# Splitting the embedding-gate weights in three chunks instead of loading stored halves, and storing the halves in the third

## The chip, the cores and the metric

One NeuronCore of one Trainium2 chip runs the whole program; the other cores are idle. Five engines work side by side, each on its own instruction queue in program order: TensorE (PE, matrix products into PSUM), VectorE (DVE), ScalarE (ACT), GpSimd (POOL) and SyncE (SP, which here issues nearly all the transfers between HBM and the on-chip memory SBUF). They meet only through semaphores. The metric is the device time of one execution in microseconds (us), the median of several runs.

## The reference, cut to what matters

One layer of a decoder on 2048 prompt tokens and 64 sample tokens, model width 1024, everything in fp32:

```
z   = rmsnorm(x) @ w_in                          # 18 column blocks of 128
mix = [gated linear attention | window attention] (z)
h   = x + rmsnorm(mix @ w_out)
f   = rmsnorm(h);  f = (silu(f @ w_gate) * (f @ w_up)) @ w_down
h   = h + rmsnorm(f)
h   = h + sigmoid(h @ w_ple_gate) * (p @ w_ple_proj)     # the embedding phase
```

## The kernel before

**Chunks and phases.** The tokens are worked through in four chunks, numbered 0 to 3 in the code: 512 columns each, and 576 in chunk 3, which also carries the sample tokens. Each chunk passes the phases z, out, ffn and ple (ple is the embedding phase: two units of `w_ple_proj`, called proj, and eight of `w_ple_gate`, called ple). `PHASES` (line 101) interleaves them: z0, z1, out0, z2, ffn0, out1, ple0, z3, ffn1, out2, ple1, ffn2, out3, ple2, ffn3, ple3.

**Units and split products.** The weights lie in HBM as 102 units of 128 x 1024 fp32 (512 KB). fp32 accuracy is kept by splitting: `wh` is the weight rounded to the format fp32r, `wl` the rest, and the activations are split the same way (`bh`/`bl`, `dh`/`dl`). A unit is 24 products on TensorE: `wh` by the large and the small half of the activations, and `wl` by the large half. The 408 uses of units are numbered in order (`UNITS`); out2 is 230 to 237, ple0 136 to 145, ple1 238 to 247, ple2 322 to 331, ffn2 begins at 248 and ffn3 at 332.

**How a unit's weights arrive.** A unit marked in `RAW` (line 188) is loaded once as `w_raw` (512 KB) and split on the chip: ACT writes `wh` (line 1142), DVE then writes `wl` (line 1522). Both halves are stored to HBM (`whd`, `wld`, lines 807 and 809). Any other use loads the two stored halves (lines 800 and 801, 2 x 512 KB). Before the change the units of z0, out0, ffn0 and ple0 are `RAW`: every weight is split at its first use and loaded as halves at the three later ones.

**Buffers.** There are slots 0 and 1 for (`wh`, `wl`), and a slot 2 that lies over the two `w_raw` buffers, so it can only be used where no split is near (line 203: slots 0 and 1 alone if a unit from one before to four after is `RAW`). A slot may be rewritten when its last unit's products are done, and, if that unit was stored, when the store has landed (`w_out`, lines 794 and 1141).

**The order around the change.** Every engine walks the same list of parts, two to a unit. In each part it does what it has of: the eviction of a finished product (`evict`), the split of the *next* unit (line 1505 on ACT, line 1893 on DVE), and the steps that `BESIDE` hangs on the part (norms, squares, splits of activations). So on DVE and ACT a weight split stands in the queue ahead of the norm steps of its part. In an embedding phase these are: in parts 0 to 3 the square sum, mean and root of norm M of the chunk; in parts 4 to 7 its application (lines 1605 and 1612); from part 6 or 8 the squares of a next norm (lines 1220 and 1574: X3 in ple0, F2 in ple1, F3 in ple2), in part 10 the halving of their sum (lines 1226 and 1580), in part 11 its mean, which is a product on PE (line 2017), in parts 14 to 17 its application and the split into `bh`/`bl`. PE takes that mean in its own order, at the end of the phase's sixth unit, and starts the seventh behind it. ACT and DVE also evict: `pjb` is the evicted proj product (line 1173), `ta` the evicted gate product (line 1178), `tb` and `mixF` the product with the gate (lines 1554 and 1556). Two PSUM accumulators alternate, so PE starts a unit only when the last but one is evicted.

**SP's queue** holds, part by part: the weight loads, the weight stores, the outputs, the residual and activation loads. A raw load waits until DVE has split the last unit from the same `w_raw` buffer; whatever stands behind it waits too.

Of the kernel before, what the change touches and what calls it, by code (L numbers as in the profile page):

```python
# [131 lines left out]
UNITS, FIRST, BOUNDS = [], {}, {}  # L132
# [4 lines left out]
NU = len(UNITS)  # L137
# [12 lines left out]
def done(n):  # L150

    return G0[n + 1]
# [8 lines left out]
PART0 = [0]  # L161
# [12 lines left out]
for _n, _u in enumerate(UNITS):  # L174
# [5 lines left out]
    if _u.kind == "u":  # L180
# [4 lines left out]
        LATE[PART0[_n + 1 + _wait]].append((_u.c, _f))  # L185


RAW = [any(FIRST[ph] <= _n < BOUNDS[ph][1] for ph in (("z", 0), ("out", 0), ("ffn", 0), ("ple", 0)))
       for _n in range(NU)]
def _u_kind(n):  # L190
    return UNITS[n].kind, UNITS[n].c
# [7 lines left out]
SLOT, BEFORE, COUNT = [], [], []  # L199
_last = {0: None, 1: None, 2: None}  # L200
for _n in range(NU):
# [4 lines left out]
    BEFORE.append(_last[_s])  # L206
    _last[_s] = _n
RAW_IN = [sum(1 for _m in range(_n + 1) if RAW[_m] and SLOT[_m] == SLOT[_n]) for _n in range(NU)]
STORES = RAW_IN
CACHED_IN = [sum(1 for _m in range(_n + 1) if not RAW[_m] and SLOT[_m] == SLOT[_n]) for _n in range(NU)]  # L210
FIRST_USE = {}
for _n, _u in enumerate(UNITS):
    FIRST_USE.setdefault(_u.w, _n)

LOADS = [[] for _ in range(NU)]
for _n in range(2, NU):
# [185 lines left out]
def build(nc, A, O):  # L402
    ctx = ExitStack()
    with ctx:
# [87 lines left out]
        ph = put("R", 2 * n_ + 2 * PT * 4, "ph", [P, KP, PT], f32r)  # L492
# [239 lines left out]
        for c in range(CHUNKS):  # L732
            for j in range(N_Z):
                before = val[j % 4]
# [41 lines left out]
        def _(sp):  # L776

            def load_weights(n):

                s, before = SLOT[n], BEFORE[n]  # L780
                if RAW[n]:
                    prev = [m for m in range(n) if RAW[m] and SLOT[m] == s]
                    third = [m for m in range(n) if SLOT[m] == 2]
                    if prev:

                        sp.wait_ge(w_lod, RAW_NO[prev[-1]] + 1)
                    if third:
                        sp.wait_ge(gd, done(third[-1]))
                    sp.dma_start(w_raw[s][:], A["w"][UNITS[n].w, :, :]).then_inc(w_in[s], 16)
                    return  # L790
                if before is not None:
                    sp.wait_ge(gd, done(before))
                    if RAW[before]:
                        sp.wait_ge(w_out[s], 32 * STORES[before])
                if s == 2:
                    split = [m for m in range(n) if RAW[m]][-1]
                    sp.wait_ge(w_lod, RAW_NO[split] + 1)
                first = FIRST_USE[UNITS[n].w]
                sp.wait_ge(w_out[SLOT[first]], 32 * STORES[first])
                sp.dma_start(wh[s][:].bitcast(f32), whd[UNITS[n].w, :, :]).then_inc(w_large[s], 16)  # L800
                sp.dma_start(wl[s][:].bitcast(f32), wld[UNITS[n].w, :, :]).then_inc(w_small[s], 16)
# [194 lines left out]
            for n in range(NU + 1):  # L996
                for p in range(PART0[n], PART0[n + 1] if n < NU else NPART + 1):
                    if n < NU and p == PART0[n]:
                        for m in LOADS[n]:
                            load_weights(m)  # L1000
                    if n + 1 < NU and p == PART0[n] + 1 and RAW[n + 1]:
                        store_weights(n + 1)
                    for e in EVICT[p]:
                        evict(*e)
                    for s in BESIDE[p]:
                        step(*s)
# [117 lines left out]
        def _(act):  # L1124
# [9 lines left out]
            def split(n):  # L1134

                s, before = SLOT[n], BEFORE[n]
                act.wait_ge(w_in[s], 16 * RAW_IN[n])
                if before is not None:
                    act.wait_ge(gd, done(before))
                    if RAW[before]:  # L1140
                        act.wait_ge(w_out[s], 32 * STORES[before])
                A_(wh[s][:], w_raw[s][:], ACT.Copy).then_inc(w_hi, 1)  # L1142

# [1296 lines left out]
```

## Time and profile before

| | |
|---|---|
| median of 3 runs | 2751.39 us (2748.86 to 2751.85) |
| the profiled execution | 2749.02 us |
| its span from the first to the last instruction | 2747.2 us |
| PE busy (products) | 2683.4 us, 98% |
| DVE, ACT, POOL busy | 1237.5 us (45%), 855.9 us (31%), 197.7 us (7%) |
| chain that ended last | PE 89%, DVE 5%, ACT 2%, DMA 2% |
| mean granted TensorE clock | 0.993 of 2.4 GHz |
| moved by DMA | 579.83 MB, mean 211 GB/s |

Times in the rows below are us from the start of the span. The three embedding phases that the change touches run from 946.2 to 1017.4 (ple0), 1613.17 to 1672.23 (ple1) and 2188.61 to 2247.89 (ple2). A busy PE is read with care: products are pipelined, so a product row is longer (some 0.39 us at 512 columns) than the distance from one to the next (some 0.23 us); where PE stands still its row begins with an idle time in brackets and what ended it.

### The profile page before, as it was taken

The page shows a single profiled execution, that of the slowest core. Times are in us where ns is not written, and L with a number is a line of the kernel's source. Part 1 is how long each engine was busy: PE and PEld are TensorE (multiplying, and loading weights), DVE is VectorE, ACT ScalarE, POOL GpSimd, SP SyncE. Part 2 cuts the span into 40 slices and gives each one's busy share as a digit, 9 for nine tenths or more (in the row PEclk, how much of TensorE's full clock was granted, in tenths as well). Part 3 has the DMA queues.
Part 4 walks back from the last instruction along what each step waited for, and adds up shares of the span by engine and source line. Part 5 has one row for each costly group of instructions (what it writes and reads, how often), then busy time and mean ns, then how long its engine had stood idle before and what let it go on. Part 6 is the DMA issues. An engine that isn't in the chain of part 4 may idle for free.

```text
span 2747.2 us, 38826 instructions
## 1 busy us (share of the span) xinstructions
PE 2683.4 (98%) x15360; PEld 2247.7 (82%) x15360; DVE 1237.5 (45%) x2161; ACT 855.9 (31%) x1698; POOL 197.7 (7%) x384
## 2 busy tenths in 40 slices
PE   6999999999999989999999999999999999999998
PEld 4777777877786769978777777777787989999998
DVE  6455653555556573134432666354224561111234
ACT  4345532343334443122222343333122431000012
POOL 0032000111100000101110001121000000000000
PEclk9999999999999999999999999999999999999999
DMA  7965687877777686745544576444445675444454
GB/s 256 323 213 185 214 292 249 274 249 247 240 243 260 246 319 198 233 170 179 177 154 179 205 260 226 155 156 172 158 163 186 219 266 184 158 165 169 165 192 142
DMA packets 214308, 579.83 MB, mean 211 GB/s; under 512 B 25824, under 2 KB 64608, under 8 KB 213728
## 3 DMA queue, kind: packets, MB, share of 16 engines
q1 hardware_dynamic: 213488, 575.26, 60.7%
q8 instruction: 122, 2.00, 0.3%
q0 software_dynamic: 640, 2.10, 0.2%
q14 instruction: 58, 0.48, 0.0%
HBM read 430.80 MB, written 147.65 MB: 211 GB/s over the span
## 4 chain that ended last, share of the span: by engine, by line
PE 89%; DVE 5%; ACT 2%; DMA 2%; issue 1%; SPq 1%; POOL 0%; DVEq 0%; ACTq 0%; POOLq 0%
PE ps L2006 60%; PE ps L1923 19%; PE ps L2091 2%; PE ps L2111 1%; PE ps L2173 1%; PE ps L2211 1%; PE ps L2195 1%; PE ps L2200 1%; DMA wh<-whd 1%; DVE ssq L1574 1%; DMA wld<-wl 1%; DVE bl L1624 1%; PE ps L2039 1%; DVE wl L1522 1%; ACT wh L1142 0%
## 5 line engine op out<-in xcount | busy, mean ns | idle before, releaser
L2006 PE MATMUL ps<-bh,wh 128*128 128x288 f32 (+1 forms) x1696 | 514.2, 346 | 1.3 <-ACT ta L1178 1.3
L2006 PE MATMUL ps<-bl,wh 128*128 128x288 f32 (+1 forms) x1696 | 508.7, 343 | 0.0
L2006 PE MATMUL ps<-bh,wl 128*128 128x288 f32 (+1 forms) x1696 | 508.6, 343 | 0.0
L2006 PEld LDWEIGHTS ps<-bh,wh 128*128 128x128 f32 x1696 | 295.9, 189 | 41.5 <-issue 5.5
L2006 PEld LDWEIGHTS ps<-bh,wl 128*128 128x128 f32 x1696 | 295.7, 189 | 35.9
L2006 PEld LDWEIGHTS ps<-bl,wh 128*128 128x128 f32 x1696 | 296.3, 189 | 33.6
L2006 PE MATMUL ps<-gh,wh 128*128 128x512 f32 (+1 forms) x880 | 290.1, 362 | 8.2 <-issue 3.2
L2006 PE MATMUL ps<-gl,wh 128*128 128x512 f32 (+1 forms) x880 | 285.0, 356 | 0.0
L2006 PE MATMUL ps<-gh,wl 128*128 128x512 f32 (+1 forms) x880 | 284.8, 356 | 0.0
L1536 DVE SCALAR_TENSOR_TENSOR tb<-ta,ps 128x512 f32<-128x512 f32 (+1 forms) x88 | 61.9, 703 | 389.5 <-ACT ta L1161 389.5
L1546 DVE TENSOR_TENSOR mixF<-mixF,ps 128x512 f32<-128x512 f32 (+1 forms) x160 | 112.1, 703 | 241.9 <-PE ps L2006 241.7
L1196 ACT ACTIVATE gh<-tb 128x512 fp32r<-128x512 f32 (+1 forms) x88 | 56.4, 641 | 491.5 <-DVE tb L1541 266.3
L1522 DVE TENSOR_TENSOR wl<-w_raw,wh 128x1024 fp32r<-128x1024 f32 x102 | 125.0, 1226 | 146.9 <-ACT wh L1142 146.8
L2006 PEld LDWEIGHTS ps<-gh,wh 128*128 128x128 f32 x880 | 156.7, 189 | 41.8 <-issue 7.3
L1541 DVE TENSOR_TENSOR tb<-tb,ps 128x512 f32<-128x512 f32 (+1 forms) x88 | 61.9, 703 | 268.0 <-PE ps L2006 230.5
L2006 PEld LDWEIGHTS ps<-gh,wl 128*128 128x128 f32 x880 | 156.9, 189 | 23.6
L2006 PEld LDWEIGHTS ps<-gl,wh 128*128 128x128 f32 x880 | 157.0, 189 | 21.1
L1923 PE MATMUL ps<-bh,wh 128*128 128x512 f32 (+1 forms) x656 | 167.4, 394 | 6.1 <-ACT bh L1259 2.2
L1923 PE MATMUL ps<-bl,wh 128*128 128x512 f32 (+1 forms) x656 | 167.6, 389 | 0.1
L1161 ACT ACTIVATE ta<-ps 128x512 f32<-128x512 f32 (+1 forms) x88 | 53.7, 610 | 351.7 <-PE ps L2006 259.5
L1923 PE MATMUL ps<-bh,wl 128*128 128x512 f32 (+1 forms) x656 | 162.8, 387 | 0.0
L1142 ACT ACTIVATE wh<-w_raw 128x1024 fp32r<-128x1024 f32 x102 | 107.5, 1055 | 157.3 <-PE ps L2006 64.6
(212 smaller groups left out, 3907.4 us busy)
## 6 DMA issues: line engine op xcount, KB each, us to landing
wh<-whd SPq DMA_DIRECT2D x306, 512.0 KB, 3.6
wl<-wld SPq DMA_DIRECT2D x306, 512.0 KB, 4.5
w_raw<-in_w SPq DMA_DIRECT2D x102, 512.0 KB, 4.4
whd<-wh SPq DMA_DIRECT2D x102, 512.0 KB, 5.3
wld<-wl SPq DMA_DIRECT2D x102, 512.0 KB, 6.1
zt<-zd SPq DMA_DIRECT2D x16, 1024.0 KB, 7.7
zd<-zst SPq DMA_DIRECT2D x56, 256.0 KB, 4.9
res_m<-in_x SPq DMA_DIRECT2D x24, 256.0 KB, 6.2
```

Of the source, the lines that this page charges most:

```text
L1142: A_(wh[s][:], w_raw[s][:], ACT.Copy).then_inc(w_hi, 1)
L1161: A_(flat(ta[:, 0:width(c)], c), acc(g, c), ACT.Tanh, scale=0.5).then_inc(a_sig, 1)
L1196: A_(dst[:, f % 4, :], tb[:, 0:width(c)], ACT.Copy, scale=0.5).then_inc(a_gh, 1)
L1522: V.tensor_tensor(wl[s][:, hb], w_raw[s][:, hb], wh[s][:, hb].bitcast(f32), ALU.subtract).then_inc(w_lod, 1)
L1536: V.scalar_tensor_tensor(flat(tb[:, 0:w], c), flat(ta[:, 0:w], c), 1.0, acc(g, c), ALU.add, ALU.mult).then_inc(ev[g % 2], 1)
L1541: V.tensor_tensor(flat(tb[:, 0:w], c), flat(tb[:, 0:w], c), acc(g, c), ALU.mult).then_inc(ev[g % 2], 1)
L1546: V.tensor_tensor(flat(mF(c, m), c), flat(mF(c, m), c), acc(g, c), ALU.add).then_inc(ev[g % 2], 1)
L1574: V.tensor_tensor(ssq[:, 0:n], ssq[:, 0:n], sq[k % 2][:, 0:n], ALU.add).then_inc(v_ss, 1)
L1624: V.tensor_tensor(lo[:, k, :], src, hi[:, k, :].bitcast(f32), ALU.subtract).then_inc(a_lo, 1)
L1923: mm = MM(out, ww[SLOT[n]][:, blk * P:blk * P + P], xx[:, k, r_], start=(first and x == kinds[0]), stop=(last_ and x == kinds[-1]))
L2006: last = MM(out, ww[SLOT[n]][:, w_], xx[:, kk, r_], start=(j == 0 and x == 0), stop=(j == len(ks) - 1 and x == 2))
L2091: last = MM(level_bank(r_, l, w)[:, q * 2 * rt:(q + 1) * 2 * rt].rearrange("p (h i) -> p h i", h=2), kd[i % 4][rows(r_), q, 0:w], qd[i % 4 ...
```

## The change

The units of ple1 and ple2 become `RAW` as well: they are loaded as `w_raw` and split again by ACT and DVE, in place of loading two stored halves. A new list `STORED` marks the last raw use of each unit; only that one is stored. So the ten units of ple0 and ple1 are no longer stored, those of ple2 are, and ple3 loads what ple2 stored. `RAW` also decides two more things: the slots (units 234 to 248 and 322 to 331 now use slots 0 and 1 alone, without slot 2), and the order of the 24 products of the gate units of ple1 and ple2 (`BY_PART`: first all eight with `wh` and the large half, and `wl` last, so that the products can begin before `wl` is there).

```diff
-RAW = [any(FIRST[ph] <= _n < BOUNDS[ph][1] for ph in (("z", 0), ("out", 0), ("ffn", 0), ("ple", 0)))
+RAW = [any(FIRST[ph] <= _n < BOUNDS[ph][1] for ph in (("z", 0), ("out", 0), ("ffn", 0), ("ple", 0), ("ple", 1), ("ple", 2)))
        for _n in range(NU)]
...
-STORES = RAW_IN
+
+STORED = [RAW[_n] and all(UNITS[_m].w != UNITS[_n].w or not RAW[_m] for _m in range(_n + 1, NU)) for _n in range(NU)]
+STORES = [sum(1 for _m in range(_n + 1) if STORED[_m] and SLOT[_m] == SLOT[_n]) for _n in range(NU)]
...
-FIRST_USE = {}
-for _n, _u in enumerate(UNITS):
-    FIRST_USE.setdefault(_u.w, _n)
+SPLIT_LAST = {_u.w: _n for _n, _u in enumerate(UNITS) if STORED[_n]}
...
-                    if RAW[before]:
+                    if STORED[before]:
                         sp.wait_ge(w_out[s], 32 * STORES[before])
...
-                first = FIRST_USE[UNITS[n].w]
+                first = SPLIT_LAST[UNITS[n].w]
...
-                    if n + 1 < NU and p == PART0[n] + 1 and RAW[n + 1]:
+                    if n + 1 < NU and p == PART0[n] + 1 and STORED[n + 1]:
                         store_weights(n + 1)
...
-                    if RAW[before]:
+                    if STORED[before]:
                         act.wait_ge(w_out[s], 32 * STORES[before])
```

What this does to three queues is shown next. First ACT from the end of out2 into ple1 (`mixO` is the out product, `sq` and `ssq_part` belong to the square sum of norm M2, `pjb` is the evicted proj product, and `ssq`, `rs` on lines 1234 and 1238 are its root):

```order
 L1156 ACTIVATE mixO<-ps 128x512
+L1142 ACTIVATE wh<-w_raw_53 128x1024
 L1220 ACTIVATE sq<-mixO 128x512
 L1156 ACTIVATE mixO<-ps 128x512
+L1142 ACTIVATE wh<-w_raw_54 128x1024
 L1220 ACTIVATE sq<-mixO 128x512
 L1226 ACTIVATE ssq_part_51<-ssq 128x512
 L1173 ACTIVATE pjb<-ps 128x512 x4
+L1142 ACTIVATE wh<-w_raw_53 128x1024
 L1234 ACTIVATE ssq<-ps,cols 128x512
```

A weight split now stands ahead of the last square of M2, and so ahead of the first evictions of the proj products, on which PE waits for a free accumulator.

Then DVE in ple1, first at the end of norm M2 (lines 1580 to 1594 are its halving and root, 1605 and 1612 its application), then from the sixth part on (`tb` and `mixF` are a unit's last step, `ssq` is now the square sum of norm F2):

```order
 L1580 TENSOR_TENSOR ssq_part_52<-ssq,ssq_part_51 128x512
+L1522 TENSOR_TENSOR wl<-w_raw_53,wh 128x1024
 L1589 TENSOR_TENSOR ssq<-rs 128x512
 L1591 SCALAR_TENSOR_TENSOR ssq<-ps,cols,ssq 128x512
 L1594 SCALAR_TENSOR_TENSOR rs<-ssq,rs 128x512
+L1522 TENSOR_TENSOR wl<-w_raw_54,wh 128x1024
 L1605 SCALAR_TENSOR_TENSOR mixO<-mixO,cols,rs 128x512 x2
 L1612 TENSOR_TENSOR mixO<-mixO,res_m 128x512 x2
```

```order
 L1556 SCALAR_TENSOR_TENSOR mixF<-tb,mixF 128x512
+L1522 TENSOR_TENSOR wl<-w_raw_54,wh 128x1024
 L1574 TENSOR_TENSOR ssq<-ssq,sq 128x512 x4
 L1554 SCALAR_TENSOR_TENSOR tb<-ta,pjb 128x512
 L1556 SCALAR_TENSOR_TENSOR mixF<-tb,mixF 128x512
+L1522 TENSOR_TENSOR wl<-w_raw_53,wh 128x1024
 L1580 TENSOR_TENSOR ssq_part_52<-ssq,ssq_part_51 128x512
```

A weight split stands ahead of the application of M2, and two stand between a gate product's last step and the halving of the square sum of F2; a third of that kind stands one unit earlier.

Last SP in ple2, where the stores now are (`res_m` and `hd3` are the residual loads and the stored sum of norm M3):

```order
+L789 DMA w_raw0_53<-in_w 128x1024
 L858 DMA res_m_71<-in_x 128x576 x8
-L800 DMA wh0<-whd 128x1024
-L801 DMA wl0<-wld 128x1024
-L800 DMA wh1<-whd 128x1024
-L801 DMA wl1<-wld 128x1024
-L966 DMA hd3<-mixO_85 128x576 x4
```

```order
+L807 DMA whd<-wh0 128x1024
+L809 DMA wld<-wl0 128x1024
+L789 DMA w_raw1_54<-in_w 128x1024
+L807 DMA whd<-wh1 128x1024
+L809 DMA wld<-wl1 128x1024
+L789 DMA w_raw0_53<-in_w 128x1024
+L966 DMA hd3<-mixO_85 128x576 x2
```

The pairs of loads behind the eight residual loads are gone; the first weight store of ple2's second unit stands behind those eight loads instead, and a raw load between every two stores.

## Rows read from the trace of the kernel before

**Rows 1.** The page: PE; two groups of line, engine, work; a DMA issue.

```profile
PE 2683.4 (98%) x15360; PEld 2247.7 (82%) x15360; DVE 1237.5 (45%) x2161; ACT 855.9 (31%) x1698; POOL 197.7 (7%) x384
...
L1522 DVE TENSOR_TENSOR wl<-w_raw,wh 128x1024 fp32r<-128x1024 f32 x102 | 125.0, 1226 | 146.9 <-ACT wh L1142 146.8
...
L1142 ACT ACTIVATE wh<-w_raw 128x1024 fp32r<-128x1024 f32 x102 | 107.5, 1055 | 157.3 <-PE ps L2006 64.6 <-PE ps L1923 62.5 <-DMA wld<-wl 15.1
...
wld<-wl SPq DMA_DIRECT2D x102, 512.0 KB, 6.1
```

**Rows 2.** Windows: length, busy PE, PEld, DVE, ACT, POOL; clock; DMA share, GB/s.

```profile
946.20:1017.40 71.20, 59.94 (x248) 46.91 (x246) 48.10 (x64) 32.55 (x46) 0.00 (x0) 0.95 0.92 345
1613.17:1672.23 59.06, 57.37 (x245) 45.65 (x244) 40.82 (x62) 26.81 (x42) 0.00 (x0) 1.00 0.85 296
2188.61:2247.89 59.28, 57.31 (x250) 46.05 (x249) 42.96 (x61) 28.12 (x42) 0.00 (x0) 1.00 0.78 283
1568.20:1613.17 44.97, 44.97 (x194) 36.52 (x195) 27.69 (x42) 18.85 (x31) 0.00 (x0) 1.00 0.65 234
900.83:946.20 45.37, 45.37 (x194) 36.59 (x195) 28.86 (x43) 19.80 (x32) 0.00 (x0) 1.00 0.60 213
992.00:994.00 2.00, 2.00 (x7) 1.69 (x6) 1.74 (x2) 1.98 (x2) 0.00 (x0) 0.50 0.80 235
```

**Rows 3.** The same view: two stretches up to the halving in ple1, ple2.

```profile
1633.10:1648.02 14.92, 14.73 (x64) 11.65 (x62) 14.30 (x22) 6.29 (x12) 0.00 (x0) 1.00 0.98 322
2208.90:2224.87 15.97, 14.72 (x64) 11.64 (x62) 15.35 (x23) 7.83 (x13) 0.00 (x0) 1.00 0.75 272
```

**Rows 4.** Timeline of PE: start, us, line, work, [idle before, ended by].

```profile
951.01 0.50 PE L2006 MATMUL ps<-ph,wh 128*128 128x512 f32 x1 [1.84 <-ACT pjb L1173]
...
1616.56 0.50 PE L2006 MATMUL ps<-ph,wh 128*128 128x512 f32 x1 [0.42 <-ACT pjb L1173]
```

**Rows 5.** Timeline of PE at the means of X3, F2 and F3.

```profile
991.24 1.33 PE L2017 MATMUL ps<-ssq_part,mean_r 128*128 128x288 f32 x4 [6.24 <-DVE ssq_part L1580]
992.36 1.48 PE L1923 MATMUL ps<-dh,wh 128*128 128x512 f32 x3
...
1648.07 0.73 PE L2017 MATMUL ps<-ssq_part,mean_r 128*128 128x512 f32 x2 [0.24 <-DMA wl<-wld]
1649.83 0.47 PE L2006 MATMUL ps<-dh,wh 128*128 128x512 f32 x1 [1.02 <-issue]
...
2224.93 0.80 PE L2017 MATMUL ps<-ssq_part,mean_r 128*128 128x288 f32 x4 [1.31 <-DVE ssq_part L1580]
```

**Rows 6.** Timeline of ACT: weight splits in ple0; last proj evictions in ple1, ple2.

```profile
962.57 1.06 ACT L1142 ACTIVATE wh<-w_raw 128x1024 fp32r<-128x1024 f32 x1 [1.42 <-DMA wld<-wl]
...
972.37 1.06 ACT L1142 ACTIVATE wh<-w_raw 128x1024 fp32r<-128x1024 f32 x1 [4.32 <-DMA wld<-wl]
...
1625.74 0.60 ACT L1173 ACTIVATE pjb<-ps 128x512 f32<-128x512 f32 x1 [0.80 <-PE ps L2006]
...
2201.49 0.60 ACT L1173 ACTIVATE pjb<-ps 128x512 f32<-128x512 f32 x1 [0.80 <-PE ps L2006]
```

**Rows 7.** Timeline of DVE in ple0.

```profile
963.67 1.23 DVE L1522 TENSOR_TENSOR wl<-w_raw,wh 128x1024 fp32r<-128x1024 f32 x1 [4.53 <-ACT wh L1142]
964.81 1.41 DVE L1605 SCALAR_TENSOR_TENSOR mixO<-mixO,cols,rs 128x512 f32<-128x512 f32 x2
...
969.87 0.68 DVE L1554 SCALAR_TENSOR_TENSOR tb<-ta,pjb 128x512 f32<-128x512 f32 x1
...
973.46 1.22 DVE L1522 TENSOR_TENSOR wl<-w_raw,wh 128x1024 fp32r<-128x1024 f32 x1 [2.18 <-ACT wh L1142]
```

**Rows 8.** Timeline of ACT: eviction of the last but one unit of ple1, ple2.

```profile
1670.44 0.58 ACT L1178 ACTIVATE ta<-ps 128x512 f32<-128x512 f32 x1
...
2247.04 0.58 ACT L1178 ACTIVATE ta<-ps 128x512 f32<-128x512 f32 x1
```

## The prediction, made before the changed kernel was run

> **What bounds the kernel now.** I read the page first: TensorE is busy for 2683.4 of 2747.2 us [rows 1], so a change gains or costs what it does to the 64 us in which TensorE stands still or is slowed. Next I read the three embedding phases as windows [rows 2]. They do the same products, yet ple0, which splits and stores its weights, takes 71.20 us, ple1 59.06 and ple2 59.28. Splitting and storing is therefore dear, but the reader should not conclude that it is the transfers: I looked for what TensorE waits for. In ple0 the largest wait, 6.24 us, is for the halving of the square sum of norm X3 on VectorE [rows 5]; a further 1.84 us is for ScalarE to evict a proj product [rows 4]. The same two places exist in ple1 and ple2, with 0.42 us at the proj product [rows 4], and with the mean at the edge: VectorE works 14.30 of the 14.92 us up to the halving in ple1, and 15.35 of 15.97 in ple2 [rows 3]. There TensorE waits little (0.24 and 1.31 us, [rows 5]), but VectorE has no room left. Whatever is put into that stretch delays TensorE almost in full.
>
> **The price of one split** is 1.06 us on ScalarE and 1.23 on VectorE; on a busy VectorE the next instruction starts 1.14 us later (963.67 to 964.81) [rows 1, 6, 7]. Twenty splits are added, 21 and 23 us of work in all, but only those ahead of something TensorE waits for count.
>
> **ple0 loses its stores: a gain.** ScalarE's split of the fourth unit waits 1.42 us for a store, that of the fifth 4.32 us [rows 6]; the second wait ends late enough for TensorE to feel it. Without stores the first split comes 1.4 us earlier, and VectorE reaches the gate step that begins at 969.87 at 968.4. Behind the two instructions of that step, of 0.7 us each, stands the next VectorE split; now at 973.46, it then begins at some 969.7 [rows 7]. From that split to the halving VectorE is busy without a break, so the mean comes 973.46 - 969.7 = 3.8 us earlier, and ple0 with it: **-3.8**. More is not in it: ple0 would still have all its splits and the 576 columns of X3. The bounds are -1.9 (only the fifth unit's wait goes) and -9 (below). DMA engines are 0.92 busy in ple0 and 0.85 and 0.78 in the other two [rows 2], so transfers are close to full there, which is the best argument for a larger gain. The Trainium skill, "Perfetto Trace Analysis", section 'What "DMA-bound" means', counts busy DMA engines as one of the things that a kernel can be bound on. By that rule ple0 would shrink towards ple1's 59.06; the row that names VectorE behind the 6.24 us speaks against it, and I keep it as a rival.
>
> **ple1 splits, without stores: a loss in four places.**
> - Proj. One more split stands ahead of the eviction that TensorE waits for. ple0 shows the place with the splits (1.84 us of idle time) and ple1 without (0.42) [rows 4]: **+1.4**.
> - The mean of F2. The application of M2 now stands behind the split of the fourth unit (241). ScalarE can do that split after its last proj eviction, 1625.74 + 0.60 [rows 6], so VectorE's half begins at 1627.4. ple0 needs 6.2 us from such a split to the gate step behind the application (963.67 to 969.87) [rows 7]; that gives 1633.6 in place of 1633.10 [rows 3], or 0.5 later. Three more splits of 1.14 lie in the full stretch: 3.4. The halving ends 3.9 us later, at 1651.9, and TensorE goes on some 0.6 us behind it, at 1652.5, where it now goes on at 1649.83 [rows 5]; in that row 1.02 us is no wait for VectorE, and I take it to be the late halves of the seventh unit's weights, which are not loaded any more. **+2.7**, with 3.9 as the upper bound, and 0.4 as the lower, if VectorE finds room for all but the first.
> - The start of ffn2. Its first unit needs the accumulator that ScalarE frees at 1670.44 + 0.58 = 1671.02 [rows 8], 1.2 us ahead of the end of the phase at 1672.23 [rows 2]. That eviction stands behind the application and split of F2, which alternates between the two engines, and two weight splits (units 246, 247) now stand in it: 2.3 - 1.2 = **+1.1**; 0 if they fit beside.
> - Slots. The out phase of chunk 2 takes 44.97 us with three units in slot 2, that of chunk 1 45.37 with one [rows 2]: 0.2 us for each unit. Units 234, 237 and 246 leave slot 2 outside the stretch that waits anyway: **+0.6**. Two slots are enough for the loads: chunk 1's out phase ends on two slots and TensorE is busy for all of its 45.37 us. The added load waits for `w_lod` on SP hold up the outputs behind them, not a weight: each raw load is asked for three units, some 17 us, ahead.
>
> Together **+5.8** for ple1.
>
> **ple2 splits and stores.** Proj +1.4, as in ple1. The mean of F3: the split of the fourth unit waits here for the store of the second, which stands behind eight residual loads as in ple0; I take the same 1.42 us. ScalarE is done with proj at 2201.49 + 0.60 [rows 6], so VectorE's half begins at 2204.6, the application at 576 columns takes 0.6 more than the 6.2, and the gate step starts at 2211.4 in place of 2208.90 [rows 3]: 2.5. With three splits (3.4) the halving ends 5.9 us later: **+5.9**. If stores cost nothing it is 4.5; if the 4.32 us of ple0 come too, 10. ple2 has no loads of the next chunk, which stood ahead of the store in ple0 that caused those 4.32, so I leave them out. The start of ffn3: 2247.04 + 0.58 [rows 8] is 0.3 us ahead of 2247.89, so of 2.3 us **+2.0** remain; the two last stores also stand ahead of the load of ffn3's first unit on SP, which may add 1 (a store lands in 6.1 us, [rows 1]). Slots: one unit, +0.2. Together **+9.5**.
>
> **The clock.** After the 6.24 us wait the granted clock is 0.50, the 1.2 GHz level, and the first three products take 1.48 us [rows 2, 5] where three at full clock take 0.23 us from one to the next. That costs 1 us. The new waits are of 4 to 6 us; I count 1 for ple2 and 0.5 for ple1, and leave ple0's as it is: **+1.5**, between 0 and 3.
>
> **Sum.** -3.8 + 5.8 + 9.5 + 1.5 = **+13.0 us**. On the profiled execution's 2749.02 that is 2762.0. That run lies 2.4 us under the median of the runs, 2751.39; against the median, which is what counts, it is **2764.4 us**, 0.47% slower.
>
> **Rivals.**
> 1. *The transfers were the limit (faster).* If ple0's waits all come from the stores, its mean is no longer late: -1.9 (the fifth unit's wait), -6.2 and -1 of clock, -9.1. If further the splits of ple1 and ple2 fit beside other work, and ple2's stores do not crowd since the next chunk's loads are missing, only the proj places cost, 2.8. That is 2751.4 - 6.3 = 2745.1. It decides for this if VectorE has 3.4 us to spare up to the halving; the rows give it 0.62 us in each [rows 3]. By the skill's rule on DMA-bound kernels it would be so. Chance 0.06.
> 2. *No change.* ple0 gains 6, since the chain runs shorter than I have it; ple1 costs 2.5 and ple2 4 because ScalarE and VectorE overlap better: 2751.9. The step that would do it is the application of M2 slipping in ahead; the order forbids that. Chance 0.11.
> 3. *The stores of ple2 behave as in ple0 (much slower).* One split waits the 4.32 us more, the mean comes 10 us late, the clock falls for longer, and ffn3's first weights are late by 1: +7 on the forecast, 2771. Chance 0.15.
> 4. *It does not do what it says.* The order shows the splits and stores where they should be; only the slots could surprise, and they cost under 1 us. No chance of its own.
>
> **How the numbers follow.** My forecast has 0.68, from 2757 to 2770: chance within the bounds of its terms. A measurement of this kernel can tell 0.2%, 5.5 us, from no change: 2745.9 to 2756.9. Faster takes rival 1, 0.06; the same takes rival 2 and a little of the forecast, 0.13; slower the rest, 0.81. The range that should hold the time 8 times in 10 reaches from 2755 (ple0 at -6, the ends of ffn at 0) to 2773 (rival 3).
>
> **What would show it.** Right: in the changed trace ple0 some 67 us long, its X3 mean still waiting about 4.5 us; ple1 some 65 us, with a VectorE wait of some 4 us at the mean where 0.24 stands now; ple2 some 69 us with one of 5 us or more; proj waits near 1.8 us in all three; first units of ffn2 and ffn3 waiting 1 and 2 us for an eviction. Wrong: ple1 under 61 us, which would say that VectorE's full stretch had room; or ple0 under 63, which would say that the stores were its limit.

## The result, and the profile after

The changed kernel takes **2770.99 us** (median of 4 runs, 2768.77 to 2772.06) against 2751.16 for the kernel before on the same chip: a ratio of **1.0066, interval 1.0055 to 1.0078**, 19.8 us slower. The forecast was 13.0 us slower, with a range that holds the measured time. The profiled execution of after took 2772.05 us, with a span of 2770.3.

The page of after, first the busy time of the engines, then two groups and the issues of `w_raw` (count, size, median us to landing); the answering rows are [rows 1]:

```profile
PE 2693.0 (97%) x15360; PEld 2251.8 (81%) x15360; DVE 1260.7 (46%) x2181; ACT 873.6 (32%) x1718; POOL 197.8 (7%) x384
...
L1522 DVE TENSOR_TENSOR wl<-w_raw,wh 128x1024 fp32r<-128x1024 f32 x122 | 149.7, 1227 | 175.2 <-ACT wh L1142 175.1
...
L1142 ACT ACTIVATE wh<-w_raw 128x1024 fp32r<-128x1024 f32 x122 | 128.5, 1054 | 150.3 <-PE ps L2006 64.6
...
w_raw<-in_w SPq DMA_DIRECT2D x122, 512.0 KB, 4.6
```

Twenty splits more on each of the two engines, at the same price as before, and 569.35 MB moved in place of 579.83: less traffic, more time. PE is "busy" 9.6 us longer with the same 15360 products; a product counts as busy for longer when the clock is lower, which is the first hint of what follows.

The windows of after (length, busy PE, PEld, DVE, ACT, POOL; granted clock; DMA share, GB/s): ple0, ple1, ple2, and four short stretches in them:

```profile
950.53:1019.36 68.83, 61.12 (x247) 48.04 (x246) 47.94 (x64) 32.18 (x46) 0.00 (x0) 0.95 0.60 207
1615.39:1683.03 67.64, 61.16 (x246) 47.84 (x244) 49.81 (x69) 34.77 (x51) 0.71 (x1) 0.95 0.58 189
2198.68:2269.29 70.61, 61.72 (x250) 47.92 (x249) 53.30 (x70) 36.26 (x51) 0.00 (x0) 0.95 0.83 305
955.50:958.90 3.40, 3.40 (x9) 2.63 (x10) 0.02 (x1) 0.86 (x2) 0.00 (x0) 0.51 0.99 357
1621.20:1624.50 3.30, 3.30 (x9) 2.53 (x8) 0.00 (x0) 0.60 (x1) 0.00 (x0) 0.50 0.96 321
2204.90:2208.20 3.30, 3.30 (x9) 2.52 (x9) 0.00 (x0) 0.60 (x1) 0.00 (x0) 0.50 0.99 344
2242.40:2245.70 3.30, 3.08 (x9) 2.70 (x10) 2.25 (x4) 1.87 (x2) 0.00 (x0) 0.50 0.91 249
```

Against [rows 2], ple0 is 2.4 us shorter, ple1 8.6 and ple2 11.3 longer. All three run at a mean clock of 0.95, which only ple0 did before. In each short stretch PE is busy almost throughout, yet at 0.50, the 1.2 GHz level: nine products where full clock gives about fourteen. Such a stretch of 3.4 us therefore costs some 1.7 us and shows in no wait. (A stretch at this level is called half clock below.)

The timeline of PE in the three phases, only the instructions that began after idle time (in brackets, with what ended it):

```profile
955.33 0.63 PE L2006 MATMUL ps<-ph,wh 128*128 128x512 f32 x1 [1.83 <-ACT pjb L1173]
...
993.30 1.33 PE L2017 MATMUL ps<-ssq_part,mean_r 128*128 128x288 f32 x4 [4.43 <-DVE ssq_part L1580]
...
1620.19 0.50 PE L2006 MATMUL ps<-ph,wh 128*128 128x512 f32 x1 [1.83 <-ACT pjb L1173]
...
1657.44 0.73 PE L2017 MATMUL ps<-ssq_part,mean_r 128*128 128x512 f32 x2 [3.71 <-DVE ssq_part L1580]
...
1683.03 2.11 PE L1923 MATMUL ps<-bh,wh 128*128 128x512 f32 x8 [0.84 <-issue]
...
2203.65 0.50 PE L2006 MATMUL ps<-ph,wh 128*128 128x512 f32 x1 [2.01 <-ACT pjb L1173]
...
2236.23 2.13 PE L1923 MATMUL ps<-dh,wl 128*128 128x512 f32 x8 [0.76 <-DVE wl L1522]
...
2242.61 1.33 PE L2017 MATMUL ps<-ssq_part,mean_r 128*128 128x288 f32 x4 [4.26 <-DVE ssq_part L1580]
...
2269.29 3.91 PE L1923 MATMUL ps<-bh,wh 128*128 128x288 f32 x16 [1.82 <-DMA wh<-whd]
```

These are the places that the prediction named: the proj product (L2006), the mean (L2017) and the first unit of the ffn phase that follows. The mean of X3 waits 4.43 where it waited 6.24 [rows 5], that of F2 3.71 for 0.24, that of F3 4.26 for 1.31. Two rows of before belong beside them, PE's wait for the fifth unit's weights in ple0, which is gone in after, and the proj wait of ple2:

```profile
973.48 2.14 PE L1923 MATMUL ps<-dh,wh 128*128 128x512 f32 x8 [1.73 <-ACT wh L1142]
...
2192.23 0.50 PE L2006 MATMUL ps<-ph,wh 128*128 128x512 f32 x1 [0.65 <-ACT pjb L1173]
```

VectorE in ple1, from the gate step to the halving of F2, shows why. The row that stands alone is before's halving; before's gate step begins at 1633.10 [rows 3]:

```profile
1639.05 0.69 DVE L1554 SCALAR_TENSOR_TENSOR tb<-ta,pjb 128x512 f32<-128x512 f32 x1
...
1640.38 1.22 DVE L1522 TENSOR_TENSOR wl<-w_raw,wh 128x1024 fp32r<-128x1024 f32 x1
...
1650.11 1.22 DVE L1522 TENSOR_TENSOR wl<-w_raw,wh 128x1024 fp32r<-128x1024 f32 x1
...
1655.56 1.22 DVE L1522 TENSOR_TENSOR wl<-w_raw,wh 128x1024 fp32r<-128x1024 f32 x1
1656.70 0.68 DVE L1580 TENSOR_TENSOR ssq_part<-ssq,ssq_part 128x512 fp32r<-128x512 f32 x1
```

```profile
1647.33 0.69 DVE L1580 TENSOR_TENSOR ssq_part<-ssq,ssq_part 128x512 fp32r<-128x512 f32 x1
```

The halving now begins 17.65 us behind the gate step, before 14.23: 3.42 more, three splits of 1.14 each, without a gap.

### The profile page after: what moved, and what is told of

Its sections match the earlier page's. It is cut to its first block, busy times and chain, and to the rows that moved or that the text cites. A ratio compares the mean times of both kernels' runs of the same rounds, so it can differ in the third digit from the quotient of the medians.

```text
span 2770.3 us, 38860 instructions
## 1 busy us (share of the span) xinstructions
PE 2693.0 (97%) x15360; PEld 2251.8 (81%) x15360; DVE 1260.7 (46%) x2181; ACT 873.6 (32%) x1718; POOL 197.8 (7%) x384
## 2 busy tenths in 40 slices
DMA packets 211429, 569.35 MB, mean 206 GB/s; under 512 B 25504, under 2 KB 64288, under 8 KB 210848
## 4 chain that ended last, share of the span: by engine, by line
PE 87%; DVE 6%; ACT 2%; issue 2%; DMA 1%; SPq 1%; POOL 0%; DVEq 0%; ACTq 0%; POOLq 0%
PE ps L2006 57%; PE ps L1923 20%; PE ps L2091 2%; PE ps L2111 1%; PE ps L2173 1%; PE ps L2211 1%; DMA wh<-whd 1%; DVE wl L1522 1%; DVE ssq L1574 1%; PE ps L2195 1%; PE ps L2200 1%; ACT wh L1142 1%; PE ps L2039 1%; DVE bl L1624 0%; DVE mixO L1605 0%
## 5 line engine op out<-in xcount | busy, mean ns | idle before, releaser
L2006 PE MATMUL ps<-bh,wh 128*128 128x288 f32 (+1 forms) x1696 | 514.1, 346 | 1.4 <-ACT ta L1178 1.3
L2006 PE MATMUL ps<-bl,wh 128*128 128x288 f32 (+1 forms) x1696 | 509.3, 343 | 0.0
L2006 PE MATMUL ps<-bh,wl 128*128 128x288 f32 (+1 forms) x1696 | 509.0, 343 | 0.0
L2006 PEld LDWEIGHTS ps<-bh,wh 128*128 128x128 f32 x1696 | 295.6, 189 | 42.0 <-issue 5.9
L2006 PEld LDWEIGHTS ps<-bh,wl 128*128 128x128 f32 x1696 | 296.0, 189 | 36.0
L2006 PEld LDWEIGHTS ps<-bl,wh 128*128 128x128 f32 x1696 | 295.9, 189 | 33.6
L2006 PE MATMUL ps<-gh,wh 128*128 128x512 f32 (+1 forms) x880 | 289.7, 362 | 8.2 <-issue 3.2
L2006 PE MATMUL ps<-gl,wh 128*128 128x512 f32 (+1 forms) x880 | 284.9, 356 | 0.0
L2006 PE MATMUL ps<-gh,wl 128*128 128x512 f32 (+1 forms) x880 | 284.7, 356 | 0.0
L1522 DVE TENSOR_TENSOR wl<-w_raw,wh 128x1024 fp32r<-128x1024 f32 x122 | 149.7, 1227 | 175.2 <-ACT wh L1142 175.1
L2006 PEld LDWEIGHTS ps<-gh,wh 128*128 128x128 f32 x880 | 156.5, 189 | 41.7 <-issue 7.3
L2006 PEld LDWEIGHTS ps<-gh,wl 128*128 128x128 f32 x880 | 156.9, 189 | 23.5
L1142 ACT ACTIVATE wh<-w_raw 128x1024 fp32r<-128x1024 f32 x122 | 128.5, 1054 | 150.3 <-PE ps L2006 64.6
L2006 PEld LDWEIGHTS ps<-gl,wh 128*128 128x128 f32 x880 | 156.9, 189 | 21.2
```

Source lines behind the costliest of these rows:

```text
L1522: V.tensor_tensor(wl[s][:, hb], w_raw[s][:, hb], wh[s][:, hb].bitcast(f32), ALU.subtract).then_inc(w_lod, 1)
L2006: last = MM(out, ww[SLOT[n]][:, w_], xx[:, kk, r_], start=(j == 0 and x == 0), stop=(j == len(ks) - 1 and x == 2))
```

## The experiments

Two theories stood against each other. The **theory of places**: the added splits cost where they stand in a full queue ahead of something that PE waits for (the eviction of proj on ACT, the halving on DVE), and hardly anywhere else. The **theory of transfers**: raw loads and stores set the length of a phase, and the splits fit beside them. A third question came up with the result: whether the half-clock stretches belong to the change. Kernels are named by their labels, phase lengths are in us.

### Where the stores stand

```diff
 e1_store_first (against after)
-STORED = [RAW[_n] and all(UNITS[_m].w != UNITS[_n].w or not RAW[_m] for _m in range(_n + 1, NU)) ...
+STORED = [RAW[_n] and all(UNITS[_m].w != UNITS[_n].w or not RAW[_m] for _m in range(_n)) ...
 e2_ple1_only (against after)
-RAW = [... ("ple", 0), ("ple", 1), ("ple", 2)))
+RAW = [... ("ple", 0), ("ple", 1)))
```

> The changed kernel with one thing undone: the halves are stored at their first split, in ple0, and no longer in ple2; ple1 and ple2 still split again. Place theory (the splits cost because they stand in ScalarE's and VectorE's queues ahead of what TensorE waits for): ple1 stays at 67 to 68 us; ple0 goes back to 71 to 73; ple2 keeps its waits at the proj product (about 2.0 us) and at the mean (about 4.3 us) and loses only the wait of about 1.8 us for ffn3's first weights, so 68 to 69 us; in all 2770 to 2773 us. Store theory (the stores in ple2 make it slow): ple2 falls back to about 62 us and the whole to about 2765 us.

> Half of the change: ple1 splits again and stores, ple2 loads the stored halves as before the change, ple0 does not store. Place theory: ple2 is back at 59 to 60 us, ple0 stays at 67 to 69, and ple1 costs what it did without stores (67 to 68 us) plus a wait of 1 to 2 us for the first weights of ffn2 behind the stores; in all 2757 to 2761 us. Store theory: ple1 now costs clearly more than the 67.6 us that it took without stores, by 4 us or more at the mean, and the whole is above 2762.

With the stores in ple0 as before, but all splits kept, the time is 2771.28 us (ratio to before 1.0076, 1.0063 to 1.009): as after. ple0 is 72.22 (after 68.83), ple1 67.63 and ple2 70.35 (after 67.64 and 70.61). PE in e1_store_first, at the mean of X3 and in ple2:

```profile
992.88 1.33 PE L2017 MATMUL ps<-ssq_part,mean_r 128*128 128x288 f32 x4 [6.26 <-DVE ssq_part L1580]
...
2204.26 0.50 PE L2006 MATMUL ps<-ph,wh 128*128 128x512 f32 x1 [2.01 <-ACT pjb L1173]
...
2243.08 1.33 PE L2017 MATMUL ps<-ssq_part,mean_r 128*128 128x288 f32 x4 [4.26 <-DVE ssq_part L1580]
2269.63 2.37 PE L1923 MATMUL ps<-bh,wh 128*128 128x288 f32 x16 [1.62 <-issue]
```

The wait of 6.26 at X3 is back, so the stores made it longer by 1.8. In ple2 the waits of 2.01 and 4.26 are the same with stores and without: there the splits make them, not the stores. The last row corrects a reading of after. There, PE's 1.82 at the start of ffn3 ends with the load of `wh`, issued behind the last two stores; without stores 1.62 remain, because ScalarE's eviction of `ta` ends at 2269.5. The load alone is worth 0.2. The half-clock stretch that followed this wait in after (unit 332 took 8.02 us) did not come here (6.47). That ple2 would fall to 68 to 69 us was a miss.

With splits in ple0 and ple1 only and the stores in ple1, the time is 2759.68 (1.0037, 1.0023 to 1.005): ple0 67.34, ple1 69.00, ple2 59.25 as before. ple1's share and ple2's share of the loss can thus be taken apart. The rows of ple1 in e2_ple1_only, at the mean and the start of ffn2:

```profile
1656.04 0.93 PE L2017 MATMUL ps<-ssq_part,mean_r 128*128 128x512 f32 x2 [4.36 <-DVE ssq_part L1580]
1682.35 2.14 PE L1923 MATMUL ps<-bh,wh 128*128 128x512 f32 x8 [1.54 <-DMA wh<-whd]
```

Stores add 0.65 at the mean and 0.7 behind it, 1.4 us together.

### Splits behind what PE waits for

In both kernels of this pair the splits of the second and third unit of an embedding phase stand behind the first proj eviction, that of the seventh behind the halving, and on DVE those of the second to fourth behind the norm steps of their part; e3_late_split is after with that, e4_before_late is before with it. `held` is the number of the unit at work within its embedding phase, from 0, and the unit split is the next one.

```diff
-                    for e in EVICT[p]:
...
+                    for x, e in enumerate(EVICT[p]):
                         evict(*e)
+                        if x == 0 and held in (0, 1) and p == PART0[n] + 1:
+                            split(n + 1)
-                    if 0 < n < NU - 1 and p == PART0[n] and RAW[n + 1]:
+                    if 0 < n < NU - 1 and p == PART0[n] and RAW[n + 1] and held not in (0, 1, 5):
                         split(n + 1)
...
+                    if held == 5 and p == PART0[n]:
+                        split(n + 1)
```

> The changed kernel with the same splits at other places of the two queues, in all three embedding phases: on ScalarE the splits of the second and third unit stand behind the first eviction of a proj product, that of the seventh behind the halving; on VectorE those of the second to fourth and of the seventh unit stand behind the norm steps of their part. No split is added or removed. Place theory: the waits at the proj product fall from 1.8 to 2.0 us to about 0.4 to 0.9, those at the mean by about 1.6 us each, and the stretches at half clock behind the proj waits go; 2755 to 2762 us. Store or transfer theory: no change, 2770 us.

> The kernel before with the same move in ple0 alone (ple1 and ple2 load the stored halves; ple0 splits and stores). Place theory: ple0's proj wait falls from 1.84 to about 0.5 us and its mean comes about 1.6 us earlier, so ple0 takes 67 to 69 us instead of 71.2 and the whole 2747 to 2749 us. If the stores alone set ple0's mean, only the proj wait goes: 2749 to 2750 us.

e3_late_split: 2759.82 (2754.28 to 2762.34; ratio 1.0029, 1.0015 to 1.0042), some 11 us of the 20 won back. The profiled execution took 2762.34; in it ple0 is 64.26, ple1 61.43. The proj waits of ple0 and ple1 are down to before's 0.42 in ple1 [rows 4]. So the splits' place, not their number, made most of the loss in ple1: the same ten splits cost 8.6 there in after and 2.4 here. But ple2, where the stores stand, is still 69.36. Its rows on ACT and PE:

```profile
2210.98 1.06 ACT L1145 ACTIVATE wh<-w_raw 128x1024 fp32r<-128x1024 f32 x1 [5.75 <-DMA wld<-wl]
...
2212.09 3.61 PE L1936 MATMUL ps<-dh,wh 128*128 128x512 f32 x8 [1.88 <-ACT wh L1145]
...
2253.31 2.14 PE L1936 MATMUL ps<-dh,wh 128*128 128x512 f32 x8 [1.34 <-ACT wh L1145]
2261.08 2.40 PE L1936 MATMUL ps<-bh,wh 128*128 128x288 f32 x16 [1.89 <-DMA wh<-whd]
```

A later split means a later store, and the next split into that slot waits for it (5.75 us on ACT): the proj wait falls from 2.01 to 0.65 and the wait at the mean from 4.26 to 3.13, but two waits at the weights are new (1.88 and 1.34), the first with half clock behind it; the 1.89 at the start of ffn3 was 1.82 in after. e4_before_late says the same of before: 2751.39 against 2750.67 (1.0002, 0.9993 to 1.001), where 2747 to 2749 was expected. A miss. Its proj wait is down to 0.42, but:

```profile
978.61 1.06 ACT L1145 ACTIVATE wh<-w_raw 128x1024 fp32r<-128x1024 f32 x1 [7.09 <-DMA wld<-wl]
...
979.72 3.62 PE L1936 MATMUL ps<-dh,wh 128*128 128x512 f32 x8 [4.16 <-ACT wh L1145]
```

The gain is given back four units on: e4's ple0 took 72.46 in its profile, before's 71.16.

### No stores at all

The logical end of this: the embedding weights are split in all four chunks and never stored, with the late places in all four phases (e5_no_store_late) or in the first three only (e10_no_store_late3).

```diff
-RAW = [... ("ple", 1), ("ple", 2)))
+RAW = [... ("ple", 1), ("ple", 2), ("ple", 3)))
-STORED = [RAW[_n] and all(...
+STORED = [RAW[_n] and UNITS[_n].kind not in ("proj", "ple") and all(...
```

> All four embedding phases load raw weights and split them, nothing of these ten units is stored any more, and the splits of the second, third and seventh unit stand behind the work that TensorE waits for, as in the late-split kernel. Theory 'the move pays only where nothing is stored': ple0 64 to 65 us (before 71.2), ple1 61 to 62 (59.1), ple2 61 to 62.5 (59.3; with stores and late splits it was 69.4), ple3 70 to 73 (69.5); sum within 4 us of before: 2747 to 2754, and 17 to 24 us faster than the change. Rival 'raw loads and splits in ple2 are dear without any store': ple2 stays above 67 us and the whole is at 2757 or more.

> As the kernel without stores, but in ple3 every split stands where it stood in the change (ahead of the steps of its part); in the last one the split of ple3's fourth unit stood behind the application of norm P3, and TensorE, which works through the third and fourth unit in turns, stood still for 15 us there. Theory 'that one place made ple3 86 us long': ple3 71 to 75, the whole some 13 us faster than the last kernel, 2759 to 2764. Theory on the whole 'splitting without any store still costs more than it saves': over the kernel before by 5 to 12 us, with ple0 63 to 66, ple1 61.4, ple2 65. Rival 'without stores it beats the kernel before': 2749 or less. Rival 'splits in ple3 are dear wherever they stand': ple3 over 80 us.

e5_no_store_late: 2774.78 (1.0081, 1.0066 to 1.0096), the slowest of all, a miss by over 20 us. The phases are 62.76, 61.42, 65.10 and **86.32**. ple0 to ple2 together are 189.28, before 189.50; the loss is in ple3 (69.53 before) and 3 us ahead of it. VectorE and PE in ple3:

```profile
2709.33 1.22 DVE L1530 TENSOR_TENSOR wl<-w_raw,wh 128x1024 fp32r<-128x1024 f32 x1
...
2710.76 0.82 PE L1936 MATMUL ps<-bh,wh 128*128 128x288 f32 x2 [14.99 <-DVE wl L1530]
```

ple3's third and fourth unit are worked through in turns, so PE needs the fourth's `wl` at once, and that split now stands behind the application of norm P3. e10_no_store_late3 takes the late places out of ple3: 76.16 there, 2764.41 in all (1.0055, 1.0038 to 1.0072). That is 10 us less, but still more than the 71 to 75 expected of ple3, and the whole lies 13.5 us over before, where 5 to 12 was expected. Its waits in the four phases:

```profile
987.05 1.33 PE L2030 MATMUL ps<-ssq_part,mean_r 128*128 128x288 f32 x4 [3.06 <-DVE ssq_part L1588]
...
1646.46 0.73 PE L2030 MATMUL ps<-ssq_part,mean_r 128*128 128x512 f32 x2 [2.33 <-DVE ssq_part L1588]
...
2224.70 0.79 PE L2030 MATMUL ps<-ssq_part,mean_r 128*128 128x288 f32 x4 [3.12 <-DVE ssq_part L1588]
...
2696.06 0.50 PE L1936 MATMUL ps<-bh,wh 128*128 128x288 f32 x2 [3.50 <-DVE wl L1530]
```

Without any store, DVE still makes PE wait once in every phase. In ple2 the late places bring 5.0 us where nothing is stored (70.35 in e1_store_first, 65.36 here) and 1.25 where the halves are stored (70.61 in after, 69.36 in e3_late_split), half clock included. So the stores there cost 0.3 us as long as the splits are early, and some 4 once they come late: the theory of places alone does not explain ple2. With ple0 at 64.16 e10_no_store_late3 shows how much of before's 71.16 hangs on stores and places together (7.0 us), and that ple1 to ple3 cost more than that (2.4, 6.1 and 6.6). No version of this study beats the kernel before.

### The price of the places by itself

Four kernels are the kernel before with idle instructions of 128x512 put in and nothing else: no raw loads, no slots moved. They write into the table `dist`, which chunk 3's attention still reads (the expectation took it for unread), so they compute something else than the reference and serve for their times alone; the number and size of all other instructions is the same. e6_vector_dummy has two subtractions at each of the three places of DVE in ple1, the others one to three copies on ACT ahead of the first proj eviction in ple1 and ple2.

```diff
 e6_vector_dummy (DVE)
+                    if n < NU and p == PART0[n] and n - FIRST[("ple", 1)] in (2, 3, 4):
+                        for s in range(2):
...
+                            V.tensor_tensor(spare[:, 0:PT], keep[:, 0:PT], keep[:, 0:PT], ALU.subtract).then_inc(spared, 1)
 e7_scalar_1_2 (ACT; e8_scalar_2_1 with 2 and 1, e9_scalar_3_3 with 3 and 3)
+                    if n < NU and p == PART0[n] and n in (FIRST[("ple", 1)], FIRST[("ple", 2)]):
+                        for s in range(1 if n == FIRST[("ple", 1)] else 2):
...
+                            A_(spare[:, 0:PT], keep[:, 0:PT], ACT.Copy).then_inc(spared, 1)
```

> The kernel before, with two idle VectorE subtractions of 128x512 (some 0.68 us each, 1.4 us together, to a buffer that nobody reads any more) at each of the three places in ple1 where the change puts a weight split between the gate step and the halving of F2; nothing else moves, no raw loads, no slots. Theory 'VectorE has no room in that stretch': the halving ends some 4.1 - 0.6 = 3.5 us later and TensorE's wait for the mean grows from 0.24 to 2.5 to 3.7 us; ple1 61.5 to 63.5, the whole run 2.5 to 5 us longer (2753.5 to 2756.5). Rival 'there is room, and what cost time in the change was raw loads and slots': wait under 1 us, ple1 under 60, the run as before.

e6_vector_dummy: 2756.2 against 2752.36 (1.0014, 1.0005 to 1.0023), ple1 61.96. DVE, then PE, in ple1:

```profile
1640.89 1.41 DVE L1901 TENSOR_TENSOR dist<-keep 128x512 f32<-128x512 f32 x2
...
1650.81 1.41 DVE L1901 TENSOR_TENSOR dist<-keep 128x512 f32<-128x512 f32 x2
...
1656.45 0.69 DVE L1582 TENSOR_TENSOR ssq_part<-ssq,ssq_part 128x512 fp32r<-128x512 f32 x1
...
1657.19 1.22 PE L2025 MATMUL ps<-ssq_part,mean_r 128*128 128x512 f32 x2 [2.90 <-DVE ssq_part L1582]
```

Of the three pairs two fell between the gate step and the halving, the third ahead of it, where it cost nothing. Each pair occupies the queue for 1.33, and PE's wait at the mean grew from 0.24 [rows 5] to 2.90: 2.66, twice 1.33. VectorE's stretch has no room. Behind it stands a half-clock stretch (1.7), which before's ple1 has not. The phase grew by 2.9 only; the 1.02 without a cause behind before's mean [rows 5] is gone here, which makes up most of the difference.

> The kernel before, with idle ScalarE copies of 128x512 (some 0.55 us each) ahead of the first proj eviction, where the change puts a weight split: one in ple1, two in ple2. Theory 'the ScalarE queue sets the proj wait, and a wait near 1.8 us is followed by a stretch at half clock that costs as much again': in ple2 the wait is 1.4 to 1.6 us and the unit 322 is 1.0 longer by the wait and 1.5 longer again by the clock (8.2 to 9.6 us where 7.06 stands); in ple1 the wait is 0.9 to 1.1 and the unit 238 is 0.6 longer, with or without half clock, which is what this run shows. Rival 'the clock falls for another reason than the wait (raw loads, busy neighbours)': both units longer by the wait alone. The whole run is 1.5 to 4.5 us longer than before.

> As the last kernel with the two places exchanged: two idle ScalarE copies ahead of the first proj eviction of ple1, one in ple2. Theory 'length of the wait decides on the clock': the phase with two copies shows half clock, the phase with one does not, in both kernels. Rival 'the moment decides': the same phase shows half clock in both, whatever the number of copies. Second rival 'no half clock without the split': none in either.

> The kernel before with three idle ScalarE copies of 128x512 (some 0.55 us each) ahead of the first proj eviction, in ple1 and in ple2, so that the waits pass the 1.83 and 2.01 us of the changed kernel: 1.9 to 2.2 us. With one or two copies they were 0.80 to 1.69 us, and no half clock followed. Theory 'the length of the wait decides': half clock behind both, units 238 and 322 longer by 1.5 us beyond the wait, ple1 61.5 to 62.5 and ple2 62 to 63, the run 4 to 7 us over the kernel before. Rival 'it takes the raw loads and splits around it': no half clock, ple1 some 60.2 and ple2 some 60.9, the run 2 to 3 us over the kernel before.

| kernel | median, ratio to before | ple1: copies, wait, length | ple2: copies, wait, length |
|---|---|---|---|
| before | | 0, 0.42, 59.06 | 0, 0.65, 59.28 |
| e7_scalar_1_2 | 2753.41, 1.0007 (0.9998 to 1.0017) | 1, 0.80, 59.15 | 2, 1.69, 60.29 |
| e8_scalar_2_1 | 2753.9, 1.0006 (0.9997 to 1.0016) | 2, 1.46, 59.56 | 1, 1.02, 59.60 |
| e9_scalar_3_3 | 2757.53, 1.002 (1.0011 to 1.003) | 3, 2.12, 60.43 | 3, 2.35, 62.48 |
| after | 2770.99, 1.0066 (1.0055 to 1.0078) | split, 1.83, 67.64 | split, 2.01, 70.61 |

In ple2 the phase grows by what the wait grows (1.0 for two copies); in ple1 by less, since some of it is taken up at the mean, where before has 1.02 without a cause in the profile [rows 5]. Half clock followed only one of these six waits. The rows of e9_scalar_3_3 that tell its two apart, the products and the windows behind them:

```profile
1623.61 0.51 PE L2014 MATMUL ps<-ph,wh 128*128 128x512 f32 x1 [2.12 <-ACT pjb L1175]
...
2200.96 0.50 PE L2014 MATMUL ps<-ph,wh 128*128 128x512 f32 x1 [2.35 <-ACT pjb L1175]
```

```profile
1623.60:1627.00 3.40, 3.39 (x15) 2.76 (x16) 0.19 (x1) 1.32 (x3) 0.00 (x0) 1.00 0.99 357
2202.10:2205.40 3.30, 3.30 (x10) 2.53 (x9) 0.00 (x0) 0.60 (x1) 0.00 (x0) 0.50 1.04 399
```

After 2.35 us the clock is at 0.50, after 2.12 it stays at 1.00. The waits of 0.80 to 1.69 left it alone as well. So the theory that the length of the wait decides missed in all three kernels: half clock was expected behind two copies, and none came; it was expected behind three copies in both phases, and came in one. The rival that half clock takes a weight split fails too, since e9_scalar_3_3 adds none to ple2.

### The same two kernels once more

> The changed kernel once more. Theory 'the half clock behind the waits belongs to the kernel': the three proj waits of 1.8 to 2.0 us and the two mean waits of 3.7 and 4.3 us are there again and the embedding phases lose 8 to 10 us at half clock again; ple0, ple1, ple2 within 1.5 us of 68.8, 67.6 and 70.6. Rival 'it is drawn anew in every execution': the same waits, but the half-clock loss under 6 us and a phase 1.5 us shorter for each stretch that is missing.

> The kernel before once more. Theory 'the half clock behind the waits belongs to the kernel': one half-clock stretch, behind the mean of X3 in ple0 (1.7 us lost), none in ple1 and ple2; phases 71.2, 59.1 and 59.3 within 0.5 us. Rival 'it is drawn anew in every execution': ple0 without it, or ple1 or ple2 with one, and the phase 1.5 us off.

after_again took 2770.33, before_again 2751.56. The waits of ple1 and ple2 are those of the first profiles, and so is the half clock there: 3.4 and 3.2 us lost in after, nothing in before. In ple0 it differs between executions: 3.3 and 1.7 in after, 1.7 and 3.1 in before, so that the one stretch expected of before_again's ple0 was a miss. PE's waits in ple0 of before_again:

```profile
976.04 3.68 PE L1923 MATMUL ps<-dh,wh 128*128 128x512 f32 x8 [2.27 <-ACT wh L1142]
...
993.80 1.33 PE L2017 MATMUL ps<-ssq_part,mean_r 128*128 128x288 f32 x4 [4.71 <-DVE ssq_part L1580]
```

The wait for the fifth unit's weights is 2.27 (before 1.73) and is followed by half clock; the mean then waits 4.71 in place of 6.24, so some 1.5 us of that half clock is made up there.

Over the ten profiles in which ple0's proj wait is 1.83 or 1.84, half clock follows it in four. In ple1 and ple2 it follows a proj wait of 1.83 to 2.35 in eight of nine (the ninth is the 2.12 above). Over all profiles of this study it follows the wait for a mean never at 2.3 (three cases), in five of seven from 2.90 to 3.13, and in all eighteen from 3.64 up. What decides it in a single case stays open: neither the length of the wait (2.12 without, 1.83 with) nor the splits around it (2.35 with, no split) does so alone.

## Why the prediction was right, and where its size was off

| term | forecast | measured in the first pair of profiles |
|---|---|---|
| ple0, without the clock | -3.8 | -3.9 (68.83 - 3.3 against 71.16 - 1.7) |
| ple1: proj | +1.4 | +1.4 (0.42 to 1.83) |
| ple1: mean of F2 | +2.7 | +2.65 (units 240 to 243, 26.94 for 24.29) |
| ple1: start of ffn2, slots | +1.1, +0.6 | +1.0 (unit 247), some +0.5 |
| ple2: proj | +1.4 | +1.4 (0.65 to 2.01) |
| ple2: mean of F3 | +5.9 | +4.3 (units 324 to 327: 4.9, of it 0.6 at half clock) |
| ple2: start of ffn3, slots | +2.0, +0.2 | +2.1 (unit 331; the wait is 1.82), +0.2 (unit 330) |
| the clock, ple0 to the start of ffn3 | **+1.5** | **+10.0** (11.7 lost in after, 1.7 before) |

**ple0.** The stores did hold up the mean of X3, by 1.8 us at PE, and the waits of the fourth and fifth split [rows 6] are gone, and with them PE's 1.73 at the fifth unit's weights; the two make up most of the 3.9. The chain of splits and norm steps kept 4.43 of the 6.24. Right, mechanism and size. Rival 1, that transfers are the limit, falls here: the DMA share went from 0.92 [rows 2] to 0.60 and ple0 lost 2.4 us. The Trainium skill, "Perfetto Trace Analysis", section "Identifying the Most-Contended Engine", says that occupancy misleads for DMA because there are sixteen engines. This pair of windows agrees in so far as a share of 0.92 was no bound; that the number of engines is the reason, no run here shows. Rival 2, no change, falls with ple1 and ple2, which cost 8.6 and 11.3 us.

**ple1 and ple2, the waits.** The price per place held: 1.4 ahead of the proj eviction and 1.14 for each split up to the halving. e6_vector_dummy shows it without raw loads: what is put into the stretch comes back as a wait of PE in full. e3_late_split shows it from the other side: with the same splits elsewhere, most of ple1's loss is gone. For the proj place e7_scalar_1_2 to e9_scalar_3_3 show it: each copy more lengthens the wait. Two readings that the prediction rests on need a correction. The 0.42 us at the proj product [rows 4] is ple1's alone; ple2's is 0.65. And slot 2 is left from unit 318 on, not from 322; the two units of out3 that leave it, 318 and 321, take 6.40 us either way.

**The assumed store wait of ple2 did not come.** I had put 1.42 us of ple0 into F3's mean. ScalarE's split of the fourth unit did not wait for a store in after, and e1_store_first gives the same 4.26 without stores. The 4.5 named as the lower case, "if stores cost nothing", fits the 4.3 measured. This also decides rival 3, that ple2's stores behave as in ple0, against: the total came out near its 2771, but not by its mechanism.

**The step that failed in size is the clock.** The waits were counted, but only the longest (mean of F3, half of F2) was thought to lower it, and a stretch was priced at 1 us, from its first three products [rows 5], where a whole one costs some 1.7. In fact each of the proj waits in ple1 and ple2, both new mean waits and the start of ffn3 were followed by some 3.4 us at half clock. The first pair of profiles puts 10.0 us on it, the second 6.9 (10.0 against 3.1, since before lost more in ple0, or 8.4 without the 1.5 made up there), where the forecast had 1.5 with an upper bound of 3. Without the clock the first pair sums to +9.7, from ple0 -3.9, out2 and ple1 +5.6, ple2 +8.0, where the forecast had 11.5: 1.8 us too much, most of it the store wait of 1.42, and 5 to 8.5 too little for the clock. That the two errors have opposite signs is luck; it brought the forecast closer than its parts. The range held the time by luck as well: the terms as forecast reach to 2770, and the upper end, 2773, was set for rival 3, whose mechanism did not come. Its lower end has an error that decided nothing: the two terms named for 2755 (ple0 at -6, the ends of ffn at 0) give 2759.

The phases outside vary without a link to the change that I can show. Up to ple0 all kernels of the study do the same work, yet z0 took 117.96 to 120.33 us and out0 49.32 to 51.83. In ffn2 both profiles of after lost 6.8 us at half clock and both of before 8.5, but kernels made from before lost 6.8 to 10.2. At the start of z3, behind ple0, a half-clock stretch stands in before and in after_again only; it hardly counts, as z3 took 123.99 without it and 124.17 and 124.52 with it.

## What to carry to other kernels

A cheap instruction on an engine with 45% busy time is free only where its queue has slack up to the next thing that the critical engine waits for. Read that stretch from the gate to the releasing instruction, and count every instruction put into it in full; what you move behind it is free only until its own consumers (here a store, and the next split into that slot) come late in turn. And where the critical engine is TensorE, price a new wait twice: once as idle time, once as the half clock that may follow it.

## What the runs showed of the hardware

The granted clock fell behind waits much shorter than the 6.24 us that I had in mind: 1.83 or 1.84 us was followed by half clock in ple1 in all four executions of three kernels, each time for 3.4 us (some 1.7 us lost), while 2.12 us in another kernel was not, and in ple0 the same 1.83 or 1.84 was followed by it in four of ten profiles. A busy share does not show it: PE counts as busy all through such a stretch. And less traffic did not mean less time: the kernel moves 10.5 MB less, and ple1 went from a DMA share of 0.85 to 0.58 while it became 8.6 us longer.
